# The gate product of six tiles of the last stage as three pairs by seven products

**Profiler page.** How to read it: one execution, slowest core, us unless ns; L and a number is a source line. 1 busy time by engine, 2 the same in 40 slices (tenths; PEclk the granted TensorE clock), 3 DMA queues, 4 the chain that set the end, 5 groups by cost and what they waited for, 6 DMA issues and landing times.

```text
span 744.6 us, 13629 instructions; the slowest of 8 cores (742.2 to 744.6 us)
## 1 busy us (share of the span) xinstructions
PE 733.7 (99%) x4183; PEld 367.6 (49%) x4183; DVE 461.8 (62%) x777; ACT 248.5 (33%) x460; POOL 406.9 (55%) x514
## 2 busy tenths in 40 slices
PE   7999999999999999999999999999999999999997
PEld 4784444444444444454444454555555555554443
DVE  4466657865466555557977598368736555555655
ACT  4434443322222212343434433232322222224542
POOL 4143444458778772453647585545876766513541
PEclk9999999999999999999999999999999999999999
DMA  9969997856468777676656755354345445034584
GB/s 189 226 136 151 178 199 120 137 79 84 72 102 119 111 110 135 99 122 115 132 118 113 136 118 104 47 78 73 46 70 89 75 67 86 8 114 95 143 174 138
DMA packets 67034, 83.92 MB, mean 113 GB/s; under 512 B 35858, under 2 KB 37394, under 8 KB 66964
## 3 DMA queue, kind: packets, MB, share of 16 engines
q0 software_dynamic: 31152, 48.31, 45.4%
q1 hardware_dynamic: 35808, 34.73, 17.5%
q10 hardware_dynamic: 4, 0.00, 0.0%
HBM read 115.25 MB, written 9.26 MB: 167 GB/s over the span
## 4 chain that ended last, share of the span: by engine, by line
PE 97%; DMA 2%; DVE 0%; issue 0%; ACT 0%; SPq 0%; POOL 0%; DVEq 0%; ACTq 0%; POOLq 0%
PE ps L536 61%; PE ps L712 16%; PE ps L799 8%; PE ps L844 4%; PE ps L550 3%; PE ps L652 2%; DMA xt<-xp 2%; PE ps L838 1%; PE ps L903 1%; PE ps L498 0%; DVE hb L488 0%; SPq L471 0%; ACT hb L474 0%; DVE xt L855 0%; POOL stats L478 0%
## 5 line engine op out<-in xcount | busy, mean ns | idle before, releaser
L536 PE MATMUL ps<-hT,slab 128*128 128x512 bf16 (+1 forms) x1952 | 350.2, 337 | 0.0
L536 PEld LDWEIGHTS ps<-hT,slab 128*128 128x128 bf16 x1952 | 171.1, 98 | 173.2
L420 POOL DMA_DIRECT2D slab<-w_in x128 | 70.5, 554 | 117.6 <-PE ps L536 82.2
L722 DVE TENSOR_TENSOR tmp<-ps,tmp 128x512 f32<-128x512 f32 x84 | 55.7, 685 | 48.1 <-PE ps L712 41.7
L625 DVE SCALAR_TENSOR_TENSOR qT<-tmp,XB 128x512 bf16<-128x512 f32 (+1 forms) x38 | 37.7, 1000 | 57.4 <-POOL tmp L621 57.2
L536 PE MATMUL ps<-qT,slab 128*128 128x512 bf16 (+1 forms) x320 | 64.7, 347 | 0.0
L536 PE MATMUL ps<-vT,slab 128*128 128x512 bf16 (+1 forms) x320 | 64.7, 347 | 0.0
L799 PE MATMUL ps<-wo_sb,mT 128*128 128x512 bf16 x272 | 61.8, 379 | 0.0
L621 POOL TENSOR_TENSOR tmp<-tmp 128x524 f32<-128x524 f32 (+5 forms) x60 | 58.7, 995 | 0.8
L621 POOL TENSOR_TENSOR tmp<-XB 128x526 f32<-128x526 f32 (+1 forms) x38 | 39.7, 1050 | 27.9 <-ACT XB L607 27.2
L734 ACT ACTIVATE tmp<-tmp 128x512 f32<-128x512 f32 x48 | 30.1, 630 | 66.7 <-DVE tmp L722 64.7
(11 more groups left out here) (145 smaller groups left out, 1031.6 us busy)
## 6 DMA issues: line engine op xcount, KB each, us to landing
slab<-w_in POOLq DMA_DIRECT2D x128, 256.0 KB, 6.2
xt<-xp SPq DMA_DIRECT2D x30, 512.0 KB, 6.5
yp<-xt SPq DMA_DIRECT2D x14, 512.0 KB, 4.0
slab<-w_a_out POOLq DMA_DIRECT2D x16, 256.0 KB, 4.2
slab<-w_b_out POOLq DMA_DIRECT2D x16, 256.0 KB, 7.0
wo_sb<-w_o POOLq DMA_DIRECT2D x4, 512.0 KB, 6.8
hT<-w_pgate POOLq DMA_DIRECT2D x4, 512.0 KB, 6.8
xt<-xs SPq DMA_DIRECT2D x2, 512.0 KB, 4.3
```

Of the source, the lines that this page charges most:

```text
L420: OP('pool', lambda e, d: d(e.dma_start(out=v.ap[:], in_=src)), writes=[v], sem=dsem(v, "ld"), dur=0.56, mb=0.52, key=key, nb=nb, lat=lat ...
L536: ins = e.matmul(b.ap[:, 0:N], lhsT=w.ap[:, kk, :], rhs=act[:, kk, k.rel:k.rel + N], start=(kk == 0), stop=(kk == nk - 1))
L722: OP('dve', lambda e, d: d(e.tensor_tensor(out=out.ap[:, 0:512], in0=b.ap[:, :], in1=a.ap[:, 0:512], op=ALU.add)), reads=[a, b], writes=[o ...
```

**Old kernel.**

| | before |
|---|---|
| median of 3 runs | 745.76 us (744.84 to 745.96) |
| the profiled execution | 746.19 us |
| span of the slowest core in it | 744.6 us |
| TensorE busy | 733.7 us (99%) |
| VectorE busy | 461.8 us (62%) |
| GpSimd busy | 406.9 us (55%) |
| granted TensorE clock, slowest core | 0.997 of full speed |

**Computes.**

```python
m = jax.nn.sigmoid(ga) * ya + jax.nn.sigmoid(gb) * yb
o = m @ w_o                                   # 1024 x 1024
x1 = x + _rmsnorm(o, g_post)
e = (p @ w_ple) * jax.nn.sigmoid(x1 @ w_pgate)  # 256 x 1024 and 1024 x 1024
return x1 + e
```

**Patch.** Six of the nine tiles of the last stage go in three pairs by `phase3_pair`; the last three stay single. Their w_o groups all get keys ahead of the first gate product. The sums of the blocks of w_pgate are made by GpSimd into vT, the sums over xT go into mT as in the first part. hT1 and qT serve as further buffers for x, pT and xT. The seven products are taken in the order 0 to 6 in the last stage. The w_o product of the first tile is split after six of its eight blocks. In the last tile the addition of the first piece is on GpSimd. The square's output goes to a tmp buffer in all nine tiles (`own`). The default `ke0` changes from 6.2 to 4.4, which is also the first part's.

```diff
@@ -313,6 +313,9 @@
         p_x = mkpool("xt", 4, [128, D], F32)
         x_late = [Buf("xtU", U[:, 0:D]), Buf("xtXB", XB[:, 0:D])]
         p_x.free += x_late
+        h1f = hT[1][:].rearrange("p k c -> p (k c)")
+        x_h1 = [Buf(f"xtH{i}", h1f[:, 2 * D * i:2 * D * i + 2 * D].bitcast(F32)) for i in range(4)]
+        p_x.free += x_h1
         wo_f = wo_sb[:].rearrange("p a c -> p (a c)").bitcast(F32)
         UX = {"": (U, XB), "a": (wo_f[:, 0:UW], wo_f[:, UW:2 * UW])}
         p_t = mkpool("tmp", 9, [128, TBW], F32)
@@ -321,6 +324,10 @@
         xT_late = [Buf(f"x1Tw{i}", wgrp_sb[:, 2 * i:2 * i + 2, :, :].rearrange("p g k (a c) -> p (g k a) c", c=128)) for i in range(2)]
         p_xT.free += xT_late
         p_p = mkpool("pTt", 3, [128, 2, 128], BF16)
+        p_h1 = [Buf(f"pTH{i}", h1f[:, 8 * D + 256 * i:8 * D + 256 * i + 256].rearrange("p (k c) -> p k c", k=2)) for i in range(4)]
+        p_p.free += p_h1
+        xT_q = [Buf(f"x1Tq{i}", qT[:].rearrange("p k c -> p (k c)")[:, D * i:D * i + D].rearrange("p (k c) -> p k c", c=128)) for i in range(4)]
+        p_xT.free += xT_q
         p_z = mkpool("sz", 6, [128, 512], BF16)
         p_s = Pool("stmp", [Buf(f"st{n}{i}", w[:, 16 + 512 * i:528 + 512 * i]) for n, w in (("U", U), ("XB", XB)) for i in range(2)])
         ps = [st.enter_context(nc.psum_tensor(f"ps{q}", [128, 512], F32)) for q in range(8)]
@@ -793,12 +800,13 @@
             for h in range(2):
                 b = val(p_b)
 
-                def f_o(e, d, b=b, h=h):
-                    ins = None
-                    for kk in range(8):
-                        ins = e.matmul(b.ap[:, :], lhsT=mT[:, kk, tl.rel:tl.rel + 128], rhs=wo_sb[:, kk, h * 512:(h + 1) * 512], start=(kk == 0), stop=(kk == 7))
-                    d(ins)
-                oo.append(OP('pe', f_o, reads=[res(f"wo{kk}") for kk in range(8)] + rm, writes=[b], dur=1.726, key=key + 1.7 * h))
+                for q0, q1 in ((0, 6), (6, 8)) if own and tl.rel == 0 else ((0, 8),):
+                    def f_o(e, d, b=b, h=h, q0=q0, q1=q1):
+                        ins = None
+                        for kk in range(q0, q1):
+                            ins = e.matmul(b.ap[:, :], lhsT=mT[:, kk, tl.rel:tl.rel + 128], rhs=wo_sb[:, kk, h * 512:(h + 1) * 512], start=(kk == 0), stop=(kk == 7))
+                        d(ins)
+                    oo.append(OP('pe', f_o, reads=[res(f"wo{kk}") for kk in range(q0, q1)] + rm[q0:q1], writes=[b], dur=1.726 * (q1 - q0) / 8, key=key + 1.7 * h + 0.1 * (q0 > 0)))
                 if own:
                     sq = val(p_t)
                     OP('act', lambda e, d, b=b, h=h, sq=sq: d(e.activation(out=sq.ap[:, 0:512], in_=b.ap[:, :], func=AF.Square, scale=1.0 / 32.0, accum_out=stat(3 + h, gi))),
@@ -852,8 +860,9 @@
                 OP('dve', lambda e, d, t=t, be=be, w=w: d(e.scalar_tensor_tensor(out=t.ap[:, 0:w], in0=t.ap[:, 0:w], scalar=1.0, in1=be.ap[:, 0:w], op0=ALU.add, op1=ALU.mult)),
                    reads=[be], writes=[t], dur=0.15 + 0.54 * f, key=kg + 2.5 + 2.2 * n)
                 xo = res(f"xo{gi}_{n}") if last else x
-                OP(fin, lambda e, d, t=t, c0=c0, c1=c1, w=w: d(e.tensor_tensor(out=x.ap[:, c0:c1], in0=x.ap[:, c0:c1], in1=t.ap[:, 0:w], op=ALU.add)),
-                   reads=[t, x] if last else [t], writes=[xo], dur=(1.4 if fin == 'pool' else 0.15 + 0.6 * f), key=kg + 3 + 2.2 * n)
+                fe = 'pool' if last and n == 0 else fin
+                OP(fe, lambda e, d, t=t, c0=c0, c1=c1, w=w: d(e.tensor_tensor(out=x.ap[:, c0:c1], in0=x.ap[:, c0:c1], in1=t.ap[:, 0:w], op=ALU.add)),
+                   reads=[t, x] if last else [t], writes=[xo], dur=(1.4 if fe == 'pool' else 0.15 + 0.6 * f), key=kg + 3 + 2.2 * n)
                 if last:
                     OP('sp', lambda e, d, c0=c0, c1=c1: d(e.dma_start(out=tl.y[:, c0:c1], in_=x.ap[:, c0:c1])), reads=[x, xo], writes=[res(f"y{gi}_{n}")], sem=fsem(f"st_y{gi}_{n}"), dur=0.35, mb=0.52 * w / 1024, key=kg + 5 + 2.2 * n, out=True)
             if not last:
@@ -871,7 +880,7 @@
                        reads=wv + rd, writes=[tv[n]] + homes[n][1], dur=1.43 if eng == 'dve' else 2.3, key=key + 2 * n)
             return ta, tv, [r for _, r in homes]
 
-        def phase3_pair(tls, keys, kg, T, fin='pool', own=False, xadd=('dve', 'dve')):
+        def phase3_pair(tls, keys, kg, T, fin='pool', own=False, xadd=('dve', 'dve'), order=(0, 3, 4, 5, 1, 2, 6), ke0=4.4, early=-1):
             ta, tv, th = T
             fr = [phase3_front(tl, key, kg - key + 2.0, own, xa_) for tl, key, xa_ in zip(tls, keys, xadd)]
             xT = [f[2] for f in fr]
@@ -887,7 +896,7 @@
             wv = [[res(f"wpg{4 * r + kk}") for kk in range(4)] for r in range(2)]
             out, chain = seven(lambda c, r: (lambda kk: xT[c].ap[:, 4 * r + kk, :]), lambda r, b: (lambda kk: wpg_sb[:, 4 * r + kk, 512 * b:512 * b + 512]),
                         lambda n: (lambda kk: sa[n]()[:, kk, :]), lambda n: (lambda kk: ta[n][:, kk, :]),
-                        xT, lambda r, b: wv[r], sv, tv, p_t, kg, (), order=(0, 3, 4, 5, 1, 2, 6), extra=[o for v in xT + tv for o in v.lw])
+                        xT, lambda r, b: wv[r], sv, tv, p_t, kg, (), order=order, extra=[o for v in xT + tv for o in v.lw])
             for tl in tls:
                 for jj in range(8):
                     res(f"mT{jj}_{tl.blk.idx}").rd += [o for v in sv for o in v.ops]
@@ -895,14 +904,14 @@
                 pT, x = fr[c][:2]
                 be = val(p_b)
                 t = out[c, h]
-                ke = kg + 6.2 + 0.9 * n
+                ke = kg + ke0 + 0.9 * n
 
                 def f_e(e, d, be=be, pT=pT, h=h):
                     ins = None
                     for kk in range(2):
                         ins = e.matmul(be.ap[:, :], lhsT=pT.ap[:, kk, :], rhs=wple_sb[:, kk, 512 * h:512 * h + 512], start=(kk == 0), stop=(kk == 1))
                     d(ins)
-                OP('pe', f_e, reads=[pT, res("wple")], writes=[be], dur=0.432, key=ke, after=chain[3:4])
+                OP('pe', f_e, reads=[pT, res("wple")], writes=[be], dur=0.432, key=ke, after=chain[3:4] if n > early else ())
                 OP('dve', lambda e, d, t=t, be=be: d(e.scalar_tensor_tensor(out=t.ap[:, 0:512], in0=t.ap[:, 0:512], scalar=1.0, in1=be.ap[:, :], op0=ALU.add, op1=ALU.mult)),
                    reads=[be], writes=[t], dur=0.69, key=ke + 2)
                 OP(fin, lambda e, d, t=t, x=x, h=h: d(e.tensor_tensor(out=x.ap[:, 512 * h:512 * h + 512], in0=x.ap[:, 512 * h:512 * h + 512], in1=t.ap[:, 0:512], op=ALU.add)),
@@ -998,13 +1007,19 @@
         for b in xT_late:
             b.guard = [res("wgrp")]
         t, used = run_phase2(i1, t5, LEAD, t_homes())
+        for b in x_h1 + p_h1:
+            b.guard = [res(f"hT1_{n}") for n in range(9)]
+        for b in xT_q:
+            b.guard = [res(f"qT{jj}_{kk}") for jj in range(8) for kk in range(3)]
         for b in x_late:
             b.guard = [res(f"U{n}") for n in range(3)] + [res(f"XB{n}") for n in range(3)] + [res("U_h"), res("XB_h")] + used
-        nt = len(i1.tiles)
-        for n, tl in enumerate(i1.tiles):
-            ko = t + (3.5 * n if n < 3 else 10.5 + 7.8 * (n - 3))
-            kp = t + 10.5 + 7.8 * n + 3.5 if n < nt - 3 else t + 10.5 + 7.8 * (nt - 3) + 4.35 * (n - nt + 3)
-            phase3(tl, ko, lead=kp - ko, fin='dve' if n >= nt - 3 else 'pool', last=n == nt - 1)
+        homes = [(vT[:, 4 * r:4 * r + 4, 512 * b:512 * b + 512], [res(f"vT{4 * r + i}_{b}") for i in range(4)]) for r in range(2) for b in range(2)]
+        T2 = pg_sums(homes, t - 22, 1, 'pool')
+        ot = [0.0, 3.5, 7.0, 10.4, 13.8, 17.3, 20.8, 24.2, 27.7]
+        for n, kg in ((0, 31.1), (2, 38.9), (4, 46.7)):
+            phase3_pair(i1.tiles[n:n + 2], [t + o for o in ot[n:n + 2]], t + kg, T2, own=True, order=(0, 1, 2, 3, 4, 5, 6), ke0=5.5, early=1 if n == 0 else -1)
+        for n, kg in ((6, 54.5), (7, 58.9), (8, 63.2)):
+            phase3(i1.tiles[n], t + ot[n], lead=kg - ot[n], fin='dve' if n > 6 else 'pool', last=n == 8, own=True)
 
         G.schedule()
         G.emit(nc, st)
```

**Outcome.** Change in run time: +0.33%.

| | before | after |
|---|---|---|
| median of 10 runs | 745.66 us | 747.99 us |
| ratio to before, 95% interval | | 1.0033 (1.0024 to 1.0042) |
| the profiled execution | 746.19 us | 747.36 us |
| span of the slowest core in it | 744.6 us | 745.8 us |
| VectorE busy | 461.8 us (62%) | 472.0 us (63%) |

The change makes the kernel 0.33% slower. One run of each kernel was disturbed and stands outside the ratio; in the others the changed kernel's slowest core has spans of up to 747.8 us, with the time about 1.5 us over it, so its profiled execution is one of the shorter ones.

What follows compares the result with a forecast made beforehand. TensorE was taken to bound the last stage: 745.8 us less 2.6 for saved matmuls and up to 0.5 for the moved addition gave 742.6 at best; with 0.5 to 1 us of TensorE waits, 743.4 us, range 742.2 to 745.8.

Steps and rivals of the forecast that it cites:

- TensorE bounds the stage and 12 matmuls fewer are worth 2.6 us: Last stage: TensorE runs without a gap; three pairs save 12 matmuls of 0.216 us each, 2.6 us.
- Moving the last tile's first addition to GpSimd saves up to 0.5 us: End of the last tile: the 0.69 us addition leaves VectorE's queue ahead of the last piece, saving up to 0.5 us.
- The best case: Whole kernel: both savings in full, 3.1 us off 745.8 us, given as 742.6 us.
- The saving on VectorE: Last tile: VectorE's queue of two gate multiplications and two additions loses one addition, for up to 0.5 us.
- VectorE's lag makes TensorE wait 0.5 to 1 us: Last stage: VectorE ends 3 to 4 us after w_o and hardly catches up; TensorE waits 0.5 to 1 us in all.
- VectorE's cost of a pair: Pairs: seven PSUM additions and four multiplications of about 0.69 us, 7.6 us against TensorE's 7.8 us.
- The way to the slower side: Last stage: VectorE's lag or a GpSimd sum holds banks, TensorE stands still 5 us, time 748 us; slower given 0.14.
- the sums on GpSimd: Last stage: they should fit, since nothing needs them before w_o is done, 31 us after it begins.

**Why the prediction was wrong.**

The prediction was 743.4 us, between 742.2 and 745.8, and the changed kernel took 747.99.

**The main cause of the slowdown is that the last tile's first addition, moved to GpSimd, became GpSimd's last instruction 8 us later than its last one was before, and the drain, the instruction that closes GpSimd's program, is over only 7.3 us after such an instruction ends.** In the changed kernel the addition ends at 738.23 us and the drain at 745.55, while every store had landed by 741.6: the core waits the last 4.1 us for nothing else. With this addition back on VectorE and, but for the order of the last stores, all else kept, the kernel took 743.65 us against 745.82 of the kernel before (ratio 0.9971, 0.9961 to 0.9981). With this addition alone moved in the kernel before, it took 749.84 us (ratio 1.0055, 1.0041 to 1.0068). With the addition on VectorE, and in its old place on GpSimd an addition of one column that nothing waits for, the changed kernel took 747.11 us.

**TensorE bounds the stage and 12 matmuls fewer are worth 2.6 us: right.** From the last products of phase 2 to TensorE's end the trace has 71.01 us before and 68.42 us after, 2.59 us less. With the last tile's addition back on VectorE the kernel was 2.2 us faster than the kernel before, and the interval (1.4 to 2.9 us) holds 2.6.

**Moving the last tile's first addition to GpSimd saves up to 0.5 us: this is the step that failed.** I looked at the queue of VectorE and not at what GpSimd has to do after its last instruction. The trace of the kernel before had it: GpSimd's drain lasted 8.67 us from 728.9 us on and was over at 737.6, some 6.5 us before SyncE arrived at 744.1. On the times of that trace the addition would end near 741 us on GpSimd, and 7.4 us more is some 4 us past SyncE's arrival. The term of the sum should have been +4 us in place of -0.5 us. (The best case was also added up 0.1 us too low: 745.8 - 3.1 is 742.7, not 742.6 us.)

**The saving on VectorE did not come either.** After the change VectorE's addition of 256 columns took 1.19 us beside GpSimd's, which ran from 736.97 to 738.23 us; with the addition on VectorE the two adjacent ones, of 512 and 256 columns, took 1.02 us together. VectorE's last addition ended 739.37 - 737.03 = 2.34 us after TensorE's end, against 742.16 - 740.18 = 1.98 us before: 0.36 us later, not 0.5 us earlier. With the addition on VectorE in the changed kernel it is 1.97 us. The Trainium skill, "SBUF — State Buffer", section "SBUF: two separate sides", says that a VectorE operation with two SBUF inputs and a GpSimd operation that reads SBUF exclude each other, the second waiting until the first has ended. The trace agrees but for 0.14 us: VectorE's 1.19 us began at 737.32 and ended 0.28 us after GpSimd's addition did, where an addition of 256 columns by itself takes 0.42 us.

**VectorE's lag makes TensorE wait 0.5 to 1 us: it did not.** VectorE was busy for 26.98 of the 30 us from 700 to 730 us, but the PSUM banks held out: TensorE lost nothing of the 2.59 us, and with the addition back on VectorE the trace has TensorE busy for 66.00 of 66 us. I had put VectorE's cost of a pair too high, at eleven operations of 0.69 us, 7.6 us of TensorE's 7.8. VectorE's timeline in the changed kernel has five of them in a row:

```profile
717.86 1.87 DVE L915 SCALAR_TENSOR_TENSOR tmp<-tmp,ps 128x512 f32<-128x512 f32 x3
719.65 0.68 DVE L729 TENSOR_TENSOR tmp<-ps,tmp 128x512 f32<-128x512 f32 x1
720.25 0.68 DVE L915 SCALAR_TENSOR_TENSOR tmp<-tmp,ps 128x512 f32<-128x512 f32 x1
720.85 0.68 DVE L729 TENSOR_TENSOR tmp<-ps,tmp 128x512 f32<-128x512 f32 x1
```

From 717.86 to 720.85 us five operations start 0.60 us apart, each a little before the one ahead of it ends (719.65 + 0.68 = 720.33, and the next starts at 720.25). By this pace, an estimate, eleven take 6.6 us, and VectorE can gain 1.2 us on TensorE in each pair. That this is why the banks held out was not tested.

**The way to the slower side, TensorE standing still for want of banks, was not the one taken.** Nor did the sums on GpSimd disturb the stage. The slower side came from behind TensorE's end, a stretch whose closing my sum took over as it had been. That the time came out near the 748 us named for that way is chance.

**What to carry to other kernels.**

The end of this kernel is set by the last engine to close, which need not be the one that waits for the stores. Before anything is put on an engine in the last microseconds, read that engine's closing drain in the trace: GpSimd here needs its last instruction to end more than about 7.4 us ahead of the moment at which the stores have landed, for an addition of one column as for one of 512. With the addition back on VectorE the drain is over only some 0.45 us before the stores have landed, so what shortens nothing but the work behind GpSimd's last addition can gain no more than that (an estimate from these rows, not tried). And when VectorE is to be relieved by GpSimd, look whether VectorE's next operation also reads two SBUF operands: here it took 1.19 us beside GpSimd's instead of 0.42 us.

**What the runs showed of the hardware.**

The closing drains differ widely between engines: 2.37 us on TensorE, 0.44 on VectorE, 0.39 on ScalarE, 0.01 on SyncE, and on GpSimd 8.67 us in the kernel before and 8.65 us in the changed one. The recorded length of GpSimd's drain is not a constant (10.76 us when it was issued with additions still queued, 7.58 us behind an instruction of one column), but its end is: 7.3 to 7.4 us after the end of GpSimd's last instruction in the traces of all five kernels, those of the change and the three variants. What GpSimd does in that time no trace here shows, and it was not tried; it is not a matter of that instruction's size.

The view of waits put the 4.1 us at the end down to TensorE, whose drain had been over for 4.5 us when the wait began. At a barrier of all engines the drains themselves have to be compared.
